# Forgetting and sliding heads alternate, gate projections in tiles of 256 columns beside both, and the residual gate applied to the out products

## The chip, the cores and the metric

The kernel is one program that runs on the 8 cores of one Trainium2 chip at once. The time is the device time of the slowest core, in microseconds (us). Each core has five engines with their own instruction queues: PE (TensorE: matmuls and transposes, with PEld for the weight loads), DVE (VectorE), ACT (ScalarE), POOL (GpSimd) and SP (SyncE, which issues every DMA here). Engines wait for each other through semaphores, and each runs its own instructions in the order in which they were written.

## The reference

One decoder layer over 2048 tokens of width 1024, in fp32. Cut to what matters:

```python
h = rms_norm(x, g_norm) * (1 + scale) + shift          # shift, scale, gate = c @ w_ada + b_ada
qa, ka, va, za, qb, kb, vb, fb, zb, ga, gb = split(h @ w_in)
y_a = (sliding_window(rope(qa), rope(ka), va, sinks) * silu(za)) @ w_o_swa   # 8 heads of 64, window 128
cum = cumsum(log_sigmoid(fb + b_f))
y_b = (forgetting(qb, kb, vb, cum) * silu(zb)) @ w_o_fox # 8 heads of 64, softmax(q k / 8 + cum_q - cum_k), causal
merged = sigmoid(ga) * y_a + sigmoid(gb) * y_b
x = x + gate * (merged @ w_out)
return rms_norm(x, g_final)
```

## The kernel before, in words

Each core owns two blocks of 128 tokens (c and c + 8). In the first stage, up to about 264 us, every core works out the keys and values of all 16 blocks of the forgetting branch and stores them in DRAM. Every fp32 product is made of three fp32r matmuls: hi times hi, hi times lo, lo times hi (`three`, L873 to L877).

Everything after that follows one list of steps, made by `second_stage` (L119 to L254). Each engine walks through the same list and picks out its own part of each step, so the list fixes the order on all five queues. The steps that matter here:

- **piece d, u, kk**: one eighth of a projection tile of 512 columns, 6 matmuls of 512 columns on PE (L1023). Tiles 0 to 3 are q and z of both branches; tiles 4 to 7 (`g0` to `g3`) are the columns of the two merge gates. A tile takes two PSUM banks, one for each token block; `tile_bank` (L290) says which. After its last piece **tile_out** copies it (ACT, L1349), and SP stores the gate tiles to DRAM (L743).
- **split u**: a weight unit of 512 KB is rounded to hi by ACT (`hi_unit`, L1206), the rest becomes lo on DVE and POOL (L577), and SP loads the unit three further on (L718) into the raw buffer that this frees.
- **score i, c**: scores of head i. A sliding (SWA) head has one such step, a forgetting (FOX) head six (L1070 to L1107); DVE takes their maxima (L1708, L1711). **exp i, c** is ACT's exponential of them (L1381, L1393), which frees the score bank.
- **turn_p i, g**: four transposes of probabilities on PE (L1121), copied as hi by ACT (L1403) and as lo by DVE (L1720). An SWA head has one, a FOX head six groups. **value i, g** multiplies them with the values (L1136, L1142, L1146). **head_out i** adds the halves of the value bank: two ACT copies and two POOL additions for a FOX head (L1413, L1417, L844, L850).
- **inverse i** scales the head's part of z by 1/denominator; **gate_heads j** multiplies a pair of heads with it and splits the product into hi and lo (L1752, L865, L867).
- **load_k h**, **load_v h**: SP loads 1.5 MB of keys (L704 to L706) and 1 MB of values (L712) of a FOX head, into two buffers each; `load_k` waits until the scores of head h - 2 are done.
- **gates**: ACT's sigmoid of the gate columns, read back from DRAM (**load_gates**, 2 MB). **y br, kt, half** are the branch projections, **merge** combines them, **turn_m** transposes the result, **out k, b** is the last projection.
- **weigh k**: DVE multiplies an `out` weight unit with the residual gate (`c_row`, L1782) before ACT rounds it. **residual**, **roots**, **normalize** are the end.

`HEADS` (L115) lists all SWA heads, then all FOX heads. The first loop of `second_stage` runs the 8 SWA heads, each with four pieces of the gate tiles. The second loop runs the FOX heads: in the loop of head i the six groups of i are turned and multiplied while the scores of head i + 1 are made, with nothing else beside. Its helper `turn` holds three groups back (`if len(waiting) > 2`, L191), so value i, g comes after turn i, g + 2. The transposes of the FOX loop go round three banks, and their hi and lo parts round four slots that lie in `h_own` (`pt_of`, L531); those of the SWA loop have one bank and two slots.

## Time and profile before

| | us |
|---|---|
| time, median of 3 runs | 528.85 (528.28 to 529.11) |
| time of the profiled execution | 527.15 |
| its span on the slowest core (core 4) | 525.3 |
| spans of the other cores | 515.3 to 523.6 |
| PE busy | 458.3 (87%) |
| DVE busy | 358.7 (68%) |
| ACT busy | 253.5 (48%) |
| POOL busy | 179.1 (34%) |

The span goes from the first to the last instruction of a core; the time of an execution has some 2 us around it. Busy time of PE is no proof of work at full rate: the ends of matmuls are modelled, and short gaps between them vanish. The distance from one start to the next is the better measure. "Releaser" is what ended an engine's idle time; "issue" stands where the profile shows none, and then a DMA is often behind it. The clock is TensorE's granted clock, 1.00 being 2.4 GHz and 0.50 being 1.2 GHz.

### The profile page before, as it was taken

Reading aid. Unit: us, or ns where it says so; the run is one execution under the profiler, and the core shown is the slowest. Engines: PE = TensorE matmul, PEld = TensorE weight load, DVE = VectorE, ACT = ScalarE, POOL = GpSimd, SP = SyncE. Lnnn points to the kernel's source line nnn. Section 1 sums busy time; section 2 is a strip of 40 time slices with the busy share of each in tenths; the row PEclk is TensorE's granted clock in tenths of the full one; section 3 lists DMA queues with packets and bytes.
Section 4 is the critical chain, followed back from the end, with each engine's and each line's share of the span. In section 5 each row is a group of like instructions: output and inputs, shape, how many; then the busy total and the mean of one; then the engine's idle time right before and its main releaser. Section 6 shows DMA issues by size and latency. Waiting matters only on the chain.

```text
span 525.3 us, 7601 instructions; the slowest of 8 cores (515.3 to 525.3 us)
## 1 busy us (share of the span) xinstructions
PE 458.3 (87%) x2626; PEld 383.2 (73%) x2630; DVE 358.7 (68%) x677; ACT 253.5 (48%) x481; POOL 179.1 (34%) x190
## 2 busy tenths in 40 slices
PE   2256699999999999999889999999967999999892
PEld 0135698999898989999667777767745767787662
DVE  1998776747777768764496545545665888747984
ACT  2223542515150514331554766565575988884432
POOL 3143431111111110231246745665412533258353
PEclk9977889999999999999989999999997999999998
DMA  7997459584668576544634453886788888823731
GB/s 210 315 329 240 148 153 224 134 256 129 179 182 258 148 217 168 154 117 111 189 132 153 139 166 115 226 249 209 239 205 250 282 248 283 304 80 121 245 116 80
DMA packets 54032, 101.12 MB, mean 192 GB/s; under 512 B 5781, under 2 KB 37973, under 8 KB 50134
## 3 DMA queue, kind: packets, MB, share of 16 engines
q1 hardware_dynamic: 53994, 100.63, 63.8%
q8 instruction: 21, 0.34, 0.3%
q14 instruction: 17, 0.14, 0.1%
HBM read 76.35 MB, written 24.26 MB: 192 GB/s over the span
## 4 chain that ended last, share of the span: by engine, by line
PE 53%; DVE 19%; DMA 9%; ACT 7%; issue 6%; POOL 3%; SPq 1%; ACTq 0%; DVEq 0%; POOLq 0%
PE ps L875 11%; PE ps L877 11%; PE ps L876 11%; PE ps L902 6%; DMA raw<-in_w_units 4%; DMA xt<-in_x_t 4%; DVE ada_w L1511 3%; DVE acc L1463 3%; PE ps L1121 3%; PE ps L903 3%; PE ps L1142 2%; ACT p L1393 2%; PE ps L1103 1%; ACT wd_hi L1212 1%; ACT h_own L1403 1%
## 5 line engine op out<-in xcount | busy, mean ns | idle before, releaser
L577 POOL TENSOR_TENSOR wd_lo<-raw,wd_hi 128x512 fp32r<-128x512 f32 (+1 forms) x44 | 71.7, 1630 | 73.3 <-ACT wd_hi L1212 72.5
L902 PE MATMUL ps<-h_ring,wk_hi 128*128 128x512 f32 x224 | 79.3, 397 | 2.2 <-DVE k_sum L1496 2.2
L806 POOL TENSOR_TENSOR k_lo<-k_sum,k_hi 128x256 fp32r<-128x256 f32 x32 | 23.4, 737 | 149.5 <-ACT k_hi L1247 149.5
L577 DVE TENSOR_TENSOR wd_lo<-raw,wd_hi 128x512 fp32r<-128x512 f32 x42 | 35.5, 847 | 47.8 <-ACT wd_hi L1212 47.5
L1212 ACT ACTIVATE wd_hi<-raw 128x1024 fp32r<-128x1024 f32 x44 | 46.3, 1056 | 44.2 <-PE ps L877 30.5
L875 PE MATMUL ps<-wv_hi,h_ring 128*128 128x264 f32 (+1 forms) x224 | 64.1, 286 | 0.7 <-DVE v_st L1506 0.7
L876 PE MATMUL ps<-wv_lo,h_ring 128*128 128x264 f32 (+1 forms) x224 | 63.2, 282 | 0.0
L877 PE MATMUL ps<-wv_hi,h_ring 128*128 128x264 f32 (+1 forms) x224 | 63.2, 282 | 0.0
L903 PE MATMUL ps<-h_ring,wk_lo 128*128 128x256 f32 x224 | 62.7, 280 | 0.0
L1247 ACT ACTIVATE k_hi<-k_sum 128x256 fp32r<-128x256 f32 x32 | 13.4, 417 | 101.4 <-DMA k_lo_rows<-k_lo 55.8
L875 PE MATMUL ps<-wd_hi,h_own 128*128 128x512 f32 (+1 forms) x144 | 58.1, 404 | 4.2 <-DVE wd_lo L577 3.5
L877 PE MATMUL ps<-wd_hi,h_own 128*128 128x512 f32 (+1 forms) x144 | 55.6, 386 | 0.0
L876 PE MATMUL ps<-wd_lo,h_own 128*128 128x512 f32 (+1 forms) x144 | 55.5, 385 | 0.0
L902 PEld LDWEIGHTS ps<-h_ring,wk_hi 128*128 128x128 f32 x224 | 42.0, 187 | 11.7 <-DVE k_sum L1496 2.5
L875 PEld LDWEIGHTS ps<-wv_hi,h_ring 128*128 128x128 f32 x224 | 42.2, 188 | 1.1 <-DVE v_st L1506 0.9
L1720 DVE TENSOR_TENSOR h_own<-ps,h_own 128x512 fp32r<-128x512 f32 x48 | 32.8, 687 | 14.5 <-ACT h_own L1403 14.3
L903 PEld LDWEIGHTS ps<-h_ring,wk_lo 128*128 128x128 f32 x224 | 42.3, 189 | 0.0
L1496 DVE TENSOR_REDUCE k_sum<-ps 128x256 f32<-128x512 f32 x32 | 21.6, 690 | 30.2 <-PE ps L903 29.4
L876 PEld LDWEIGHTS ps<-wv_lo,h_ring 128*128 128x128 f32 x224 | 42.2, 188 | 0.0
L877 PEld LDWEIGHTS ps<-wv_hi,h_ring 128*128 128x128 f32 x224 | 42.1, 188 | 0.0
L1121 PE MATMUL ps<-ident,p 128*128 128x128 f32 x224 | 34.2, 276 | 2.8 <-DVE h_own L1720 2.1
L1711 DVE TENSOR_REDUCE part_max<-ps 128x1 f32<-128x512 f32 x48 | 31.4, 682 | 7.5 <-PE ps L1106 7.0
(246 smaller groups left out, 1100.6 us busy)
## 6 DMA issues: line engine op xcount, KB each, us to landing
raw<-in_w_units SPq DMA_DIRECT2D x62, 512.0 KB, 5.0
ada_w<-in_ada_t SPq DMA_DIRECT2D x8, 1025.0 KB, 13.3
xt<-in_x_t SPq DMA_DIRECT2D x8, 1024.0 KB, 8.7
k_hi_twice<-k_hi SPq DMA_DIRECT2D x128, 64.0 KB, 2.4
v_parts<-v_st SPq DMA_DIRECT2D x16, 512.0 KB, 3.9
kA<-k_hi_twice SPq DMA_DIRECT2D x8, 1024.0 KB
v<-v_parts SPq DMA_DIRECT2D x8, 1024.0 KB, 7.0
k_lo_rows<-k_lo SPq DMA_DIRECT2D x32, 128.0 KB, 2.5
```

The costliest lines, as they stand in the source:

```text
L577: engine.tensor_tensor(lo[:, cols], raw_of(u)[:, cols], f32(hi[:, cols]), ALU.subtract).then_inc(done, 1)
L806: gp.tensor_tensor(k_lo[:, idx % 2, :], k_sum[:, idx % 2, :], f32(k_hi[:, idx % 2, :]), ALU.subtract).then_inc(k_lo_ready, 1)
L875: nc.tensor.matmul(o, hi, w_hi, start=begin, stop=False)
L876: nc.tensor.matmul(o, hi, w_lo, start=False, stop=False)
L877: return nc.tensor.matmul(o, lo, w_hi, start=False, stop=end)
L902: nc.tensor.matmul(o, wk_hi[:, k, cols], h[:, k, :], start=(k == 0), stop=False)
L903: return nc.tensor.matmul(o[:, 0:PT_], wk_lo[:, k, cols], h[:, k, 0:PT_], start=False, stop=(k == KT - 1))
L1121: last = nc.tensor.transpose(ps[:, turn_bank[key], s * P:(s + 1) * P], p[:, i % 2, a:a + P], ident[:])
L1212: nc.scalar.activation(unit_parts(u)[0], raw_of(u), ACT.Copy).then_inc(unit_hi, 1)
L1496: nc.vector.tensor_reduce(k_sum[:, idx % 2, :], src, AX.X, ALU.add).then_inc(k_summed, 1)
L1711: last = nc.vector.reduce_max(part_max[:, r, c:c + 1], bank, AX.X)
L1720: nc.vector.tensor_tensor(pt_of(n)[:, :, 1, :], ps[:, turn_bank[key], :].rearrange("p (s t) -> p s t", s=4), f32(pt_of(n)[:, :, 0, :]), AL ...
```

## The change

`HEADS` becomes SWA 0, 1, 2, then FOX f and SWA f + 3 in turn for f = 0 to 4, then FOX 5, 6, 7. There is one loop over the FOX heads. In the loop of head f the SWA head behind it ("side") is done too, and some pieces of the gate tiles.

```diff
-TILES = ("qb", "qa", "za", "zb", "g0", "g1", "g2", "g3")
+TILES = ("qb", "qa", "za", "zb")
+GATE_TILES = tuple(f"g{i}" for i in range(8))
...
+            if (d, n) == (2, 4):
+                order.append(("load_k", 0))
...
     def turn(i, g):
         order.append(("turn_p", i, g))
         waiting.append((i, g))
-        if len(waiting) > 2:
+        if len(waiting) > 1:
             value()
...
+    order.extend([("score", 0, 0), ("exp", 0, 0), ("load_v", 0)])
+    piece(2)
+    order.append(("score", 1, 0))
+    turn(0, 0)
+    order.extend([("inverse", 0), ("exp", 1, 0)])
+    piece(2)
+    order.append(("score", 2, 0))
+    turn(1, 0)
+    order.extend([("inverse", 1), ("exp", 2, 0), ("load_k", 1)])
+    order.extend([("score", f0, 0), ("score", f0, 1), ("score", f0, 2)])
+    piece(2)
+    order.extend([("exp", f0, 0), ("score", f0, 3)])
+    turn(2, 0)
+    order.extend([("inverse", 2), ("exp", f0, 1), ("score", f0, 4), ("score", f0, 5)])
+    piece(2)
+    gate()
+    order.extend([("exp", f0, 2), ("exp", f0, 3)])
+    piece(1)
...
+    beside_head = (5, 4, 4, 4, 3, 3, 0)
+    for f, count in enumerate(beside_head):
+        i, n = AT[FOX, f], AT[FOX, f + 1]
+        side = i + 1 if n > i + 1 else None
+        share = [count > 3, count > 0, count > 2, count > 4, count > 1]
+        if f + 2 < NH:
+            order.append(("load_k", f + 2))
         turn(i, 0)
+        if side:
+            order.append(("score", side, 0))
+        order.extend([("exp", i, 4), ("score", n, 0)])
+        piece(share[0])
         turn(i, 1)
+        order.extend([("load_v", f + 1), ("exp", i, 5), ("score", n, 1)])
+        if f == NH - 2:
+            order.append(("load_gates",))
+        if side:
+            order.append(("exp", side, 0))
+        piece(share[1])
         turn(i, 2)
+        order.extend([("score", n, 2), ("exp", n, 0), ("inverse", i)])
+        piece(share[2])
         turn(i, 3)
+        gate()
+        order.extend([("score", n, 3), ("exp", n, 1)])
+        if f >= NH - 2 - 1:
+            order.append(("split", U_OA + f - (NH - 3)))
+        turn(i, 4)
+        order.append(("score", n, 4))
+        piece(share[3])
+        turn(i, 5)
+        order.append(("score", n, 5))
+        if side:
+            turn(side, 0)
+            order.append(("inverse", side))
+        order.append(("exp", n, 2))
+        piece(share[4])
+        order.append(("exp", n, 3))
...
-    turn_bank = {x: (TURN, VALUE)[n % 2] if n < heads_from else TURN if n < fox_from else (TURN, TILE0, TILE0 + 1)[(n - fox_from) % 3]
-                 for x, n in turn_no.items()}
+    turn_bank = {x: (TURN, VALUE)[n % 2] if n < heads_from else (TURN, TILE0 + 1)[(n - heads_from) % 2] for x, n in turn_no.items()}
...
-    tile_bank = [TILE0, V_BANK, TILE0, V_BANK, TILE0, V_BANK, TILE0, TILE0]
+    tile_bank = [TILE0, V_BANK, TILE0, V_BANK] + [TILE0] * len(GATE_TILES)
...
         def pt_of(n):
-            if n < NH:
-                return pt[:, n % 2]
-            k = 2 * ((n - NH) % 4)
-            return h_own[:, k:k + 2, :].rearrange("p k (s a t) -> p (k s) a t", s=2, a=2)
+            return pt[:, n % 2]
...
+                            for kq in (k, k + 1):
+                                cols = slice(kk * CH + (kq - k) * PT_, kk * CH + (kq - k + 1) * PT_)
+                                for b in range(2):
+                                    last = three(ps[:, tile_bank[d], b * PT_:(b + 1) * PT_], h_own[:, kq, b * P:(b + 1) * P], h_own[:, kq, PT_ + b * P:PT_ + (b + 1) * P],
+                                                 wd_of(0, u)[:, cols], wd_of(1, u)[:, cols], kq == 0 and b == 0, kq == KT - 1 and b == 1)
...
                     elif step == "head_out":
-                        if kind == SWA:
...
-                            nc.vector.tensor_tensor(moved[mine, :], ps[mine, VALUE, :], moved[mine, :], ALU.add).then_inc(value_free, 1)
+                        nc.vector.tensor_reduce(head_rows[:].rearrange("p (b t) -> p b t", b=2), ps[:, VALUE, :].rearrange("p (b a t) -> p b t a", b=2, a=2),
+                                                AX.X, ALU.add).then_inc(value_free, 1)
...
-                    elif step == "weigh":
-                        nc.vector.tensor_tensor(raw_of(u), raw_of(u), c_row[:, 0:D], ALU.mult).then_inc(weighed, 1)
...
                         for n, cols in enumerate(RESIDUAL_PARTS[b]):
                             dv.wait_ge(out_half_done, 2 + b + n if b else 2)
-                            nc.vector.tensor_tensor(res[:, b, cols], out_products[:, cols], x_own[:, b, cols], ALU.add).then_inc(res_ready, 1)
+                            step_(nc.vector.tensor_tensor(res[:, b, cols], out_products[:, cols], c_row[:, cols], ALU.mult))
+                            nc.vector.tensor_tensor(res[:, b, cols], res[:, b, cols], x_own[:, b, cols], ALU.add).then_inc(res_ready, 1)
```

- The gate columns are 8 tiles of 256 columns with 2 weight units each. A piece is 12 matmuls of 256 columns in place of 6 of 512, 32 pieces in all as before. A tile has one bank, the same for all eight, and `tile_out` copies 512 elements in place of 1024; two staging buffers take the copies in turn.
- 9 pieces lie ahead of the FOX loops, 5, 4, 4, 4, 3, 3, 0 in them.
- Value i, g now comes right after turn i, g + 1; transposes go round two banks, and their hi and lo parts round two slots.
- `head_out` is the same for both kinds: one DVE reduction of the value bank to `head_rows`, one ACT copy of 64 x 256, one POOL addition of 64 x 256.
- `load_k` of head 0 moves up into tile 2, and `load_v` of head 0 to the first score. `load_gates` goes out in the loop of head 6 (before: in the loop of head 5). Maxima, denominators and their inverses get slots for each kind.
- The eight `weigh` steps go; `residual` multiplies the out products with `c_row` and then adds x.
- At the end of the heads one group fewer is turned ahead of the first `y` products.

## Rows read from the trace of the kernel before

**Rows 1.** Stretches: length, busy PE, PEld, DVE, ACT, POOL, clock, DMA, GB/s.
```profile
315.00:380.00 65.00, 63.13 (x297) 48.74 (x299) 36.83 (x71) 37.62 (x80) 38.03 (x44) 1.00 0.72 210
380.00:459.00 79.00, 68.72 (x398) 51.18 (x395) 60.23 (x126) 62.93 (x145) 24.00 (x36) 0.96 0.83 261
487.00:516.00 29.00, 26.57 (x116) 19.49 (x114) 24.85 (x26) 11.78 (x15) 12.33 (x8) 1.00 0.46 161
```

**Rows 2.** PE timeline, longest stop: start, us, line, operation, idle before.
```profile
396.57 0.76 PE L1103 MATMUL ps<-kA,qA_fox 128*128 128x512 f32 x1 [6.24 <-issue]
...
401.53 0.60 PE L1121 MATMUL ps<-ident,p 128*128 128x128 f32 x4
```

**Rows 3.** Timeline of SP's queue ahead of that stop.
```profile
381.42 0.46 SPq L704 DMA_DIRECT2D kA<-k_hi_twice  x1
...
383.31 0.82 SPq L712 DMA_DIRECT2D v<-v_parts  x1
```

**Rows 4.** The stretch of that stop, columns as in rows 1.
```profile
388.00:396.00 8.00, 1.72 (x12) 1.11 (x10) 2.50 (x8) 3.76 (x10) 0.87 (x3) 0.88 1.02 218
```

**Rows 5.** Waits of PE from 300 to 460 us on core 7: total, times, longest.
```profile
PE ps L1103 <- issue: 5.5, 1, 5.5
```

**Rows 6.** PE timeline through one FOX loop, fourth score to fourth score.
```profile
422.47 0.50 PE L1103 MATMUL ps<-kA,qA_fox 128*128 128x512 f32 x1
...
424.01 0.39 PE L1103 MATMUL ps<-kA,qA_fox 128*128 128x512 f32 x1
...
424.48 0.60 PE L1121 MATMUL ps<-ident,p 128*128 128x128 f32 x4
424.83 0.70 PE L1142 MATMUL ps<-h_own,v 128*128 128x512 f32 x2
425.38 0.60 PE L1121 MATMUL ps<-ident,p 128*128 128x128 f32 x4
...
427.21 0.71 PE L1146 MATMUL ps<-h_own,v 128*128 128x256 f32 x4
427.75 0.40 PE L1103 MATMUL ps<-kA,qA_fox 128*128 128x512 f32 x1
...
432.24 0.50 PE L1103 MATMUL ps<-kA,qA_fox 128*128 128x512 f32 x1
```

**Rows 7.** Timelines of ACT and DVE: copies of the group turned at 424.48.
```profile
425.12 0.60 ACT L1403 ACTIVATE h_own<-ps 128x512 fp32r<-128x512 f32 x1 [0.77 <-PE ps L1121]
...
426.11 0.67 DVE L1720 TENSOR_TENSOR h_own<-ps,h_own 128x512 fp32r<-128x512 f32 x1
```

**Rows 8.** Page, costliest groups: the rounding of a weight unit.
```profile
L1212 ACT ACTIVATE wd_hi<-raw 128x1024 fp32r<-128x1024 f32 x44 | 46.3, 1056 | 44.2 <-PE ps L877 30.5
```

**Rows 9.** PE timeline, first stage: first and last of thirteen 256-column matmuls in a row.
```profile
200.86 0.28 PE L875 MATMUL ps<-wv_hi,h_ring 128*128 128x256 f32 x1
...
202.28 0.28 PE L875 MATMUL ps<-wv_hi,h_ring 128*128 128x256 f32 x1
```

**Rows 10.** Chain in order of time, and PE's timeline: a weight unit that came late.
```profile
335.25 11.71 DMA raw<-in_w_units
...
349.55 0.44 PE L1154 MATMUL ps<-ident,z 128*128 128x128 f32 x2 [1.28 <-DVE pt L1720]
```

**Rows 11.** Page, DMA issues: line, count, KB each, median us to landing.
```profile
gates<-gate_rows SPq DMA_DIRECT2D x2, 1024.0 KB, 10.7
```

**Rows 12.** Timelines of PE and DVE: the last pair of heads, a weigh step.
```profile
483.33 0.50 PE L875 MATMUL ps<-h_own,az_hi 128*128 128x512 f32 x1 [1.20 <-POOL az_lo L867]
...
506.86 1.21 DVE L1782 TENSOR_TENSOR raw<-raw,c_row 128x1024 f32<-128x1024 f32 x1
...
506.99 0.49 PE L875 MATMUL ps<-wd_hi,mT_hi 128*128 128x512 f32 x1 [0.54 <-DVE wd_lo L577]
```

**Rows 13.** DVE timeline at the end: the additions of x, blocks 0 and 1.
```profile
513.30 1.23 DVE L1796 TENSOR_TENSOR res<-ps,x_own 128x1024 f32<-128x1024 f32 x1 [1.82 <-PE ps L877]
515.32 1.39 DVE L1796 TENSOR_TENSOR res<-ps,x_own 128x512 f32<-128x512 f32 x2 [0.80 <-PE ps L877]
```

More of the change, by code:

```diff
@@ L114, with units_of @@
 SWA, FOX = 0, 1
-HEADS = [(SWA, h) for h in range(NH)] + [(FOX, h) for h in range(NH)]
+HEADS = [(SWA, 0), (SWA, 1), (SWA, 2)] + [x for f in range(5) for x in ((FOX, f), (SWA, f + 3))] + [(FOX, f) for f in range(5, NH)]
+AT = {head: i for i, head in enumerate(HEADS)}
 GROUPS = {SWA: 1, FOX: 6}
+def units_of(d):
+    n = len(TILES)
+    return range(U_TILE + 4 * d, U_TILE + 4 * d + 4) if d < n else range(U_GATE + 2 * (d - n), U_GATE + 2 * (d - n) + 2)
 def second_stage():
@@ L123, in tile_steps @@
     def tile_steps(d):
-        return [[("piece", d, u, kk)] + ([("tile_out", d)] if (u, kk) == (3, 1) else [])
-                + ([("split", U_TILE + 4 * d + u + WD)] if kk and 4 * d + u + WD < 4 * len(TILES) else [])
-                for u in range(4) for kk in range(2)]
+        units = units_of(d)
+        return [[("piece", d, n, kk)] + ([("tile_out", d)] if (u, kk) == (units[-1], 1) else [])
+                + ([("split", u + WD)] if kk and u + WD < U_OA else [])
+                for n, u in enumerate(units) for kk in range(2)]
     beside = {
@@ L134, in second_stage @@
     }
-    for d in range(4):
+    for d in range(len(TILES)):
         for n, g in enumerate(tile_steps(d)):
@@ L190, in turn, with gate @@
         waiting.append((i, g))
-        if len(waiting) > 2:
+        if len(waiting) > 1:
             value()
-    for i in range(NH, last):
-        if i + 2 <= last:
-            order.append(("load_k", i + 2 - NH))
+    def gate():
+        if due:
+            order.append(("gate_heads", due.pop(0)))
+    f0 = AT[FOX, 0]
+    order.extend([("score", 0, 0), ("exp", 0, 0), ("load_v", 0)])
[3 more added lines that the diff above has]
+    order.extend([("inverse", 0), ("exp", 1, 0)])
@@ new lines, in second_stage @@
+    piece(2)
[11 more added lines that the diff above has]
+    piece(1)
+    last = AT[FOX, NH - 1]
+    beside_head = (5, 4, 4, 4, 3, 3, 0)
@@ L252, in second_stage @@
     order.extend([("residual", 0), ("residual", 1), ("roots",), ("normalize",)])
-    assert not pieces
+    assert not pieces and not due and not waiting
     return order
@@ L473, in build @@
         k_rope = sem("window_keys_turned_by_position")
-        g_stored = sem("gate_tile_stored")
+        g_stored = [sem(f"gate_tile_stored{i}") for i in range(2)]
         k_loaded = [sem(f"k_loaded{i}") for i in range(2)]
@@ L701, in load_k @@
                     if h >= 2:
-                        sp.wait_ge(s_done, score_no["score", NH + h - 2, 5] + 1)
+                        sp.wait_ge(s_done, score_no["score", AT[FOX, h - 2], 5] + 1)
                     sp.dma_start(f32(kA[:, h % 2, :]), k_twice_d[h].rearrange("a r t -> (a r) t")).then_inc(k_loaded[h % 2], 16)
@@ L709, in load_v @@
                     if h >= 2:
-                        sp.wait_ge(used_p, value_no["value", NH + h - 2, 5] + 1)
+                        sp.wait_ge(used_p, value_no["value", AT[FOX, h - 2], 5] + 1)
                     sp.dma_start(f32(v[:, h % 2]), vd[h]).then_inc(v_loaded[h % 2], 16)
@@ L734, in _ @@
                     elif step == "load_gates":
-                        sp.wait_ge(used_p, value_no["value", NH - 1, 0] + 1)
-                        sp.wait_ge(g_stored, 4 * 16)
+                        sp.wait_ge(s_done, score_no["score", AT[SWA, NH - 1], 0] + 1)
+                        for i in range(2):
+                            sp.wait_ge(g_stored[i], 16 * len(GATE_TILES) // 2)
                         for b in range(2):
@@ L807, in _ @@
                 for step, *what in order:
+                    key = (step, *what)
                     if step == "split":
```

249 lines of the change are left out of this document (107 added, 142 removed).

## The prediction

> **What bounds the kernel now.** I read the stretches of the engines first, then the waits of PE, then PE's timeline where a wait or a gap stood, and last the queues of ACT, DVE and SP around those places. The stretches [rows 1] show three regimes. In the loop of the sliding heads PE is busy 63.13 of 65 us at clock 1.00, with four pieces of a gate tile beside each head: there is little to win. In the loop of the forgetting heads PE drops to 68.72 of 79 us, while DVE (60.23) and ACT (62.93) are at their fullest and the DMA share is 0.83. From 487 us on PE has 26.57 of 29, with DVE at 24.85. So the stretch to look at is 380 to 459.
>
> Two things are lost there. The first is one stop of 6.24 us, released by "issue" [rows 2]. PE stands ahead of the first score of FOX head 2, which waits for its keys. SP sent them at 381.42 and the values of head 1 behind them at 383.31 [rows 3]; the keys are used from 396.57, 15.2 us later. In that stretch the DMA share is 1.02 at only 218 GB/s, and the mean granted clock is 0.88 [rows 4]. After the stop PE is slow: from 396.57 to 401.53 [rows 2] it does four score steps, a mask, a turn and a value group. At full rate a score step takes 0.47 us (424.01 to 424.48), a turn 0.35 (424.48 to 424.83), a value group 0.55 (424.83 to 425.38) [rows 6] and a mask some 0.06, so 2.84 us against 4.96, 2.1 more. The stop costs core 4 8.3 us. It is no accident of one core: core 7 has 5.5 us of it [rows 5].
>
> The second is latency. A FOX loop takes 432.24 - 422.47 = 9.77 us [rows 6]. PE's own work in it is 6 score steps (2.82), 6 turns (2.10), 6 value groups (3.27, the four-matmul kind at 0.54 from 427.21 to 427.75) and two masks (0.12), 8.31. So in each of the 7 loops PE waits 1.46 us in small gaps for ACT and DVE to copy a turned group, 10.2 in all.
>
> **The change, part by part.** The sum is made against the profiled execution, 527.15 us (a span of 525.3 and 1.85 around it). That is 1.7 below the median of 528.85; the difference that I find is taken off the median.
>
> *Keys and values (A).* The keys of head f + 2 are still sent at the start of loop f, but a loop with pieces now lasts up to 17 us in place of 9.8. The stop should go: -8.3. Should another core then be the slowest, -6.5.
>
> *FOX loops (B).* From the start of a turn to the value group that reads it the chain is 0.64 us until ACT starts (424.48 to 425.12), 0.60 on ACT and 0.67 on DVE, 1.91 at least; in that row DVE was busy until 426.11 and it came to 2.30 [rows 6, 7]. Before, two more turns stood between. Now value g comes right behind turn g + 1, so PE covers only a turn (0.35), a value group (0.55), a score step (0.47) and the next turn (0.35), 1.72, unless a piece of 1.4 us stands there too. By `share`, groups without a piece ("bare") are 1 in loop 0, 2 in each of loops 1 to 3, 3 in each of 4 and 5, and all 6 in loop 6: 19. A bare group misses 0.2 us by the clean chain, 0.6 by the row, and up to 0.9 if one more copy or maximum is queued ahead. I take 0.45, since half of the bare groups follow a piece: 8.6. In loops 4 to 6 the first group is bare as well and pays extra: ACT may first round a unit (1.06 [rows 8]), and DVE's reduction for `head_out` (as long as its copy, 0.67) must free the value bank, 0.7 to 1.7 each. I take 1.15: 3.4. The loops then lose 12.0 us against 10.2 before: +1.8, between -4.3 (0.2 and 0.7) and +12.0 (0.9 and 1.7). The SWA head inside a loop adds work that was there before. Two banks for the turns add a wait only where `gate_heads` takes one of them, inside the 0.45.
>
> *Ahead of the loops (C).* The wait of 1.28 us behind a unit that took 11.71 us to land [rows 10] goes, since the keys of head 0, sent beside it, move up. New is the single bank of the gate tiles: where one tile's last piece meets the next one's first (once, with only `gate_heads` between) PE waits for ACT's copy of 128 x 512, some 0.9 us by the chain up to ACT's end in rows 7, and then for the exponentials behind a rounding: +1.1. Net -0.2, between -1.3 and +1.5. SP's queue: `load_k` 0 stands in tile 2 behind a unit and ahead of the next. If its 1.5 MB hold that one up as in rows 10, the pieces wait: +0.5, between 0 and 4.
>
> *Width (D).* 384 matmuls of 256 columns for 192 of 512. Twelve of 256 take 202.28 - 200.86 = 1.42 us, 0.118 each [rows 9]; of 512, 0.235 [rows 6]. So 45.4 for 45.1 us: +0.3. The upper bound is the spacing of four 256-column matmuls of a value group, 0.135: +6.7. I take the first, as it too changes its weights at every matmul of a long row. The Trainium skill speaks against narrow tiles here (TensorEngine Tiling (Array Packing), Instruction Overhead): each matmul has about 60 cycles on top. At 2.4 GHz that would be an estimated 4.8 us for 192 more. The trace disagrees: two matmuls of 256 take what one of 512 takes.
>
> *End of the heads (E).* One group fewer is turned ahead of the first `y`, so the last exponentials are less covered: +0.4, 0 to 1.5. The 2 MB of gates took 10.7 us to land [rows 11] and now go out one loop later, behind the store of the last tile, with some 11 us until ACT asks: +0.5, 0 to 3. On SP only late fetches stand behind that.
>
> *Last pair (F).* PE waits 1.20 us for az_lo [rows 12]. Of two ACT copies and two POOL additions, one each is left, and one DVE reduction is added; the chain is over 1 us shorter: -1.2 (0 to -1.2).
>
> *Residual gate (G).* Eight DVE steps of 1.21 us go; they stood in front of the rounding and lo of each `out` unit. Three waits of PE behind lo parts, 0.54 [rows 12] and two smaller, with two slivers, make 1.6. Next late would be the loads. -1.6, 0 to -2. At the end the cover is gone: block 0's addition starts at 513.30 and takes 1.23, then block 1's halves take 1.39 from 515.32 [rows 13]. With a product before each addition, block 0 ends at 515.8, 0.45 past PE's end, and block 1 costs 1.3 more; nothing hides it, and roots, squares and stores stand behind: +1.7, 1.3 to 2.0.
>
> Sum: -8.3 + 1.8 - 0.2 + 0.5 + 0.3 + 0.9 - 1.2 - 1.6 + 1.7 = -6.1. The profiled execution would be 521.05, the median 522.75, say 522.8.
>
> **The rivals.**
> Slower: two slots and two banks tie PE to ACT and DVE in every bare group. For it: DVE and ACT are already at 76 and 80% in this stretch [rows 1], and the copies get SWA work and roundings queued ahead. Against it: 17 us loops leave each engine over 3 us of slack. At 0.9 us per bare group the loops lose 20.6, 8.6 more than taken: 531.4. It decides once a bare group costs over 0.77 us.
>
> Hardly any change: the stop comes back at another place, because a loop with four pieces moves 2.5 MB of keys and values, 1 MB of units and 0.25 MB of a stored tile, some 3.9 MB in 17 us, 230 GB/s, while the stop itself ran at 218 with share 1.02 [rows 4]. Against it: 261 GB/s held over the whole stretch at 0.83 [rows 1]. With core 7's 5.5 us [rows 5]: 528.3. The Trainium skill (DMA: Bandwidth & Descriptors, Specifications) has some 358 GB/s for a core's share of HBM; by that there would be room, but no row here comes near it.
>
> Better: the pieces hide nearly all, 0.2 and 0.7 in B, so 6.1 less: 516.7.
>
> Width: the pieces run at 0.135 us a matmul, 6.4 more: 529.2. Rows 9 speak against it.
>
> **How the numbers follow.** Forecast 0.50 (519.5 to 526.5), better 0.15, stop comes back 0.13 (526 to 531), slower 0.17 (528.5 to 533), width 0.03, none of these 0.02. The predicted time is 522.8. The range goes from 516 to 531 and leaves out some 0.15. About 0.2% (1.1 us) is what a measurement can tell from no change. Faster by more: 0.50 + 0.15 and half of the returning stop, 0.71. Within: 0.07, from the stop and the width. Slower: 0.22.
>
> **What would show it.** A: no wait of PE on "issue" over 2 us between the first FOX score and the last, keys landing over 3 us ahead of use. B: starts of successive turns; bare groups some 0.45 us longer than 1.37, loops 1 to 3 near 17.5 us, loop 6 near 12. D: pieces of 1.42 us. F and G: no wait on az_lo, no PE gap over 0.3 between 490 and the end, and the last addition some 1.7 us behind PE's last matmul's old distance. It is wrong if PE waits on ACT or DVE inside groups that have a piece, or if a loop's keys come late.

## The result: 3.7% slower, and the profile after

The changed kernel takes 548.13 us (median of 4 runs, 545.75 to 551.45), beside 528.98 for the kernel before on the same chip (528.28 to 532.53): a ratio of 1.0368, with a 95% interval from 1.0318 to 1.0418. The forecast was 522.8, with a range up to 531. The profiled execution took 545.75 us, with a span of 543.6 on core 3.

To see where the time went I cut the span of every core at four points and took the mean over the 8 cores: the last key product of the first stage, the first sliding score, the last value group of two matmuls, the first `turn_m`. All later tables use these stages.

| us, mean of 8 cores | to last key product | tiles | heads | end of heads | tail | span |
|---|---|---|---|---|---|---|
| before | 237.7 | 70.3 | 157.8 | 17.0 | 38.4 | 521.2 |
| after | 238.8 | 72.8 | 170.4 | 17.7 | 38.7 | 538.4 |

The code of the first column is unchanged, and it differs by a microsecond or two from kernel to kernel. Of the other +16.1 us, 12.6 lie in the heads and 2.5 in the tiles.

The waits of PE on core 3 from 255 to 545 us: total, times, longest.

```profile
PE ps L1160 <- ACT p L1433: 9.2, 7, 1.9
PE ps L904 <- DVE wd_lo L608: 5.4, 3, 2.9
PE ps L1142 <- ACT p L1433: 3.1, 3, 2.3
PE ps L1160 <- DVE pt L1752: 2.5, 6, 1.4
...
PE ps L904 <- issue: 1.9, 2, 1.2
```

The stop of 6.24 us [rows 2] is gone: the longest wait on "issue" is 1.2 (over all cores 1.7, on core 5, in the tail). In its place stands the first line, turns (L1160) that wait for exponentials (L1433). In PE's timeline it comes back at every loop with a sliding head:

```profile
384.10 0.63 PE L1160 MATMUL ps<-ident,p 128*128 128x128 f32 x4 [1.41 <-ACT p L1433]
...
401.45 0.28 PE L906 MATMUL ps<-wd_hi,h_own 128*128 128x256 f32 x1
403.14 0.63 PE L1160 MATMUL ps<-ident,p 128*128 128x128 f32 x4 [1.41 <-ACT p L1433]
...
422.17 0.63 PE L1160 MATMUL ps<-ident,p 128*128 128x128 f32 x4 [1.41 <-ACT p L1433]
```

A loop takes 403.14 - 384.10 = 19.04 us, where the forecast had 17.5. The stretches of these loops (columns as in rows 1) show no full engine:

```profile
384.10:403.14 19.04, 17.41 (x118) 14.62 (x118) 13.38 (x27) 12.58 (x30) 7.26 (x11) 1.00 0.70 208
403.14:422.17 19.03, 17.40 (x118) 14.61 (x118) 13.38 (x27) 12.57 (x30) 7.25 (x10) 1.00 0.65 208
```

DVE is busy 13.38 of 19.03 us, ACT 12.57, so load alone doesn't explain the loop; the order in the queues may. ACT's timeline ahead of the turn at 403.14, and then DVE's:

```profile
399.82 0.60 ACT L1441 ACTIVATE pt<-ps 128x512 fp32r<-128x512 f32 x1 [1.02 <-PE ps L1160]
401.77 0.41 ACT L1449 ACTIVATE moved<-head_rows 64x256 f32<-64x256 f32 x1 [1.36 <-DVE head_rows L1777]
402.21 0.69 ACT L1433 ACTIVATE p<-ps,neg_m 128x512 f32<-128x512 f32 x1
```

```profile
399.44 0.68 DVE L1743 TENSOR_REDUCE part_max<-ps 128x1 f32<-128x512 f32 x1
400.15 0.16 DVE L1747 TENSOR_REDUCE neg_m<-part_max 128x1 f32<-128x4 f32 x1
400.45 0.69 DVE L1752 TENSOR_TENSOR pt<-ps,pt 128x512 fp32r<-128x512 f32 x1
401.06 0.68 DVE L1777 TENSOR_REDUCE head_rows<-ps 128x256 f32<-128x512 f32 x1
```

ACT has copied the sliding head's turn by 400.42. Next in its queue is its part of `head_out` of the FOX head (L1449), which reads `head_rows`, and DVE reaches that reduction only behind a maximum and a lo part, at 401.06. The exponential behind it (L1433) had its maximum at 400.31 and could have run right behind the copy of the turn; it runs at 402.21, and PE's next turn needs its result. ACT's waits from 330 to 490 us on core 3:

```profile
ACT pt L1441 <- PE ps L1160: 21.8, 25, 2.9
ACT moved L1449 <- DVE head_rows L1777: 21.6, 15, 2.6
```

The theory now: **ACT's in-order queue**. One short copy that waits 1.4 us for DVE holds up exponentials that were ready. The rival is the forecast's own: the **narrow pipeline** (one group held back, two slots, two banks).

### The profile page after: what moved, and what is told of

Its sections match the earlier page's. It is cut to its first block, busy times and chain, and to the rows that moved or that the text cites. A ratio compares the mean times of both kernels' runs of the same rounds, so it can differ in the third digit from the quotient of the medians.

```text
span 543.6 us, 8000 instructions; the slowest of 8 cores (532.7 to 543.6 us)
## 1 busy us (share of the span) xinstructions
PE 465.1 (86%) x2822; PEld 399.3 (73%) x2822; DVE 355.8 (65%) x680; ACT 247.2 (45%) x477; POOL 169.4 (31%) x182
## 4 chain that ended last, share of the span: by engine, by line
PE 32%; issue 17%; DVE 15%; DMA 15%; ACT 8%; SPq 8%; POOL 3%; ACTq 0%; DVEq 0%; POOLq 0%
PE ps L904 7%; SPq L683 7%; DMA k_lo_rows<-k_lo 7%; PE ps L906 6%; PE ps L905 6%; PE ps L1160 3%; ACT wd_hi L1248 3%; DMA raw<-in_w_values 3%; DMA ada_w<-in_ada_t 3%; DMA raw<-in_w_units 2%; PE ps L1181 2%; DVE ada_w L1543 2%; DVE wd_lo L608 2%; DVE pt L1752 2%; ACT pt L1441 2%
## 5 line engine op out<-in xcount | busy, mean ns | idle before, releaser
L608 POOL TENSOR_TENSOR wd_lo<-raw,wd_hi 128x512 fp32r<-128x512 f32 (+1 forms) x44 | 73.1, 1662 | 98.9 <-ACT wd_hi L1248 98.1
L608 DVE TENSOR_TENSOR wd_lo<-raw,wd_hi 128x512 fp32r<-128x512 f32 x42 | 33.6, 802 | 63.6 <-ACT wd_hi L1248 63.4
L904 PE MATMUL ps<-wd_hi,h_own 128*128 128x256 f32 (+1 forms) x208 | 69.8, 336 | 6.0 <-DVE wd_lo L608 5.4
L906 PE MATMUL ps<-wd_hi,h_own 128*128 128x256 f32 (+1 forms) x208 | 67.1, 322 | 0.0
L905 PE MATMUL ps<-wd_lo,h_own 128*128 128x256 f32 (+1 forms) x208 | 67.0, 322 | 0.0
L1752 DVE TENSOR_TENSOR pt<-ps,pt 128x512 fp32r<-128x512 f32 x56 | 38.5, 689 | 24.8 <-ACT pt L1441 24.1
L904 PEld LDWEIGHTS ps<-wd_hi,h_own 128*128 128x128 f32 x208 | 40.6, 195 | 11.5 <-DVE wd_lo L608 3.9
L1441 ACT ACTIVATE pt<-ps 128x512 fp32r<-128x512 f32 x56 | 33.2, 595 | 22.4 <-PE ps L1160 21.8
L904 PEld LDWEIGHTS ps<-wv_hi,h_ring 128*128 128x128 f32 x224 | 42.2, 188 | 1.5 <-DVE v_st L1538 1.4
L905 PEld LDWEIGHTS ps<-wd_lo,h_own 128*128 128x128 f32 x208 | 40.8, 196 | 2.8
L906 PEld LDWEIGHTS ps<-wd_hi,h_own 128*128 128x128 f32 x208 | 40.4, 194 | 3.2
```

The lines of the kernel that those rows point to most:

```text
L608: engine.tensor_tensor(lo[:, cols], raw_of(u)[:, cols], f32(hi[:, cols]), ALU.subtract).then_inc(done, 1)
L904: nc.tensor.matmul(o, hi, w_hi, start=begin, stop=False)
L905: nc.tensor.matmul(o, hi, w_lo, start=False, stop=False)
L906: return nc.tensor.matmul(o, lo, w_hi, start=False, stop=end)
L1441: nc.scalar.activation(pt_of(n)[:, :, 0, :], ps[:, turn_bank[key], :].rearrange("p (s t) -> p s t", s=4), ACT.Copy).then_inc(turn_act, 1)
L1752: nc.vector.tensor_tensor(pt_of(n)[:, :, 1, :], ps[:, turn_bank[key], :].rearrange("p (s t) -> p s t", s=4), f32(pt_of(n)[:, :, 0, :]), AL ...
```

## The experiments

Each ratio is to the kernel before, measured on the same chip beside that kernel. Of two ratios whose intervals overlap, the difference isn't shown. The stages of one kernel move by a microsecond or so between executions: the heads, whose code is the same in both, take 157.8 us in the kernel before and 156.6 in `gate_alone`.

### One part of the change on the kernel before

`gate_alone`: the eight `weigh` steps go, and `residual` multiplies first, as in the diff above.

> The kernel before with the residual gate moved to the out products, and nothing else of the change. My forecast priced the part at -1.6 us (eight DVE multiplications of weight units gone) and +1.7 us (a product ahead of each addition at the end). If both hold, this kernel takes the time of before within 1 us, and all of the +19 us of the change lies elsewhere. If a hidden cost lies here, it is slower by over 2 us.

Measured: 527.74 us, ratio 1.0011 (0.9976 to 1.0045). The part costs nothing that the interval of 0.35% to either side would show, and the +19 us lie elsewhere.

`shallow`: the narrow pipeline on the kernel before.

```diff
-        if len(waiting) > 2:
+        if len(waiting) > 1:
...
-(TURN, TILE0, TILE0 + 1)[(n - fox_from) % 3]
+(TURN, TILE0 + 1)[(n - fox_from) % 2]
...
-            k = 2 * ((n - NH) % 4)
+            k = 2 * ((n - NH) % 2)
```

> The kernel before with the change's narrow pipeline alone: two groups held back become one, four slots two, three banks two. Heads keep their order, no piece stands beside the FOX heads, so all 42 groups are bare. If the narrow pipeline is the main cost (rival), a group loses 0.45 us or more: 42 x 0.45 = 19 us slower, and the pieces of the change would have hidden the better half. If a copy costs what the clean chain gives (0.2 us), it is 8 us slower. The theory of ACT's queue (exponentials behind a copy that waits for DVE's reduction) expects no wait of the turn ahead of score 5's exponential here, since the old head_out stands behind the last value group in both.

Measured: 537.78 us, 1.0213 (1.0149 to 1.0276). The heads grow by 4.1 us (157.8 to 161.9), the end of the heads by 6.3 (17.0 to 23.3), which nobody had expected. On core 6 PE waits 3.50 us there for the lo part of a late unit, and then the granted clock is 0.50, so that matmuls start 0.43 us apart and not 0.235:

```profile
491.71 0.77 PE L875 MATMUL ps<-h_own,az_hi 128*128 128x512 f32 x1 [3.50 <-DVE h_own L577]
```

```profile
491.70:497.00 5.30, 5.29 (x13) 4.15 (x14) 3.87 (x5) 0.00 (x0) 1.00 (x1) 0.50 0.59 186
```

The same value group two loops apart gives the period of a FOX loop, PE's timeline on core 6:

```profile
427.97 0.74 PE L1146 MATMUL ps<-h_own,v 128*128 128x256 f32 x4 [0.55 <-DVE h_own L1720]
...
449.93 0.74 PE L1146 MATMUL ps<-h_own,v 128*128 128x256 f32 x4 [0.55 <-DVE h_own L1720]
```

Two loops take 21.96 us, one 10.98, against 9.77 [rows 6]. That is 1.21 us more than before, 0.20 for each of the six bare groups. The forecast counted otherwise, against PE's own work of 8.31 us: so counted a loop misses 2.67 us, 0.45 for each group, and that is the size that I had taken. The 19 us of my expectation forgot that the kernel before already misses 1.46 us in each loop. Seven loops of 1.21 us would be 8.5; the heads grow by less, in part because PE waits less ahead of the first score of head 2: 2.1 us on the mean of the cores, where it was 3.7 before.

`v1_early`: on the kernel before, the values of head 1 are sent one loop earlier.

```diff
-{1: [("load_k", 0)], 3: [("load_v", 0)], 5: [("load_k", 1)]}
+{1: [("load_k", 0)], 3: [("load_v", 0)], 5: [("load_k", 1)], 6: [("load_v", 1)]}
...
-        order.extend([("load_v", i + 1 - NH), ("exp", i + 1, 0), ("score", i + 1, 2), ("score", i + 1, 3)])
+        order.extend([("load_v", i + 1 - NH)] * (i > NH) + [("exp", i + 1, 0), ("score", i + 1, 2), ("score", i + 1, 3)])
```

> The kernel before with the values of FOX head 1 sent one step earlier, in the sliding loop of head 6, and not behind the keys of head 2: SP then sends 1.5 MB at that point and not 2.5 MB in a row. My forecast put the stop ahead of FOX head 2's scores at 8.3 us on core 4. If the stop is a matter of what SP sent close together, it shrinks and the kernel is 3 to 8 us faster than before. If the transfers are bound by their sum over the stretch, the stop stays and the time is that of before within 1 us.

Measured: 529.79 us, 0.999 (0.9953 to 1.0027). The stop stays; the longest wait of PE on core 6 is

```profile
PE ps L1103 <- issue: 5.3, 1, 5.3
```

so the values sent right behind the keys don't make it. The sum of the transfers in this stretch remains as a cause, but no run varies it, so it isn't shown. Where the loops are longer the wait is shorter (`shallow`, 1.2 us more for a loop) or gone (the change, over 7 us more).

### ACT's queue

`pool_moves`: the changed kernel, and POOL makes the copy that ACT made.

```diff
+                        gp.wait_ge(value_free, i + 1)
+                        gp.tensor_copy(moved[mine, :], head_rows[other, :]).then_inc(moved_ready, 1)
...
-                        nc.scalar.activation(moved[mine, :], head_rows[other, :], ACT.Copy).then_inc(moved_ready, 1)
```

> The changed kernel, but POOL and not ACT copies the half of head_rows, so that ACT no longer waits for DVE's reduction ahead of its exponentials. If ACT's queue is the cause (16 waits of 1.4 us on average, 23 us of ACT's time, in six loops the next turn of PE waits 1.41 us), the change's time falls by 6 to 10 us. If the narrow pipeline is the cause (copies of groups one turn away), the turn's wait goes but moves into the next groups, and the time falls by less than 2 us.

Measured: 529.64 us, 1.0055 (1.0022 to 1.0087), so 3.1% less than the changed kernel's ratio. The heads fall from 170.4 to 156.3 us. PE's timeline on core 3, one loop:

```profile
374.81 0.60 PE L1162 MATMUL ps<-ident,p 128*128 128x128 f32 x4
...
392.19 0.60 PE L1162 MATMUL ps<-ident,p 128*128 128x128 f32 x4
```

17.38 us in place of 19.04, and the turns at both ends wait for nothing. ACT's exponential now stands right behind the copy of the turn:

```profile
390.49 0.60 ACT L1443 ACTIVATE pt<-ps 128x512 fp32r<-128x512 f32 x1 [1.02 <-PE ps L1162]
391.01 0.69 ACT L1435 ACTIVATE p<-ps,neg_m 128x512 f32<-128x512 f32 x1
```

More is won than the 6 to 10 us expected. On core 3 the stretch of the heads shrinks by 15.5 us: 4.8 ahead of loop 1, 7.8 in loops 1 to 6 (105.44 to 97.63), 2.9 behind them. Each place had a copy of `head_out` ahead of an exponential.

`pool_idle`: the same, and ACT makes a copy of that size that waits for nothing.

```diff
+                    elif step == "head_out":
+                        nc.scalar.activation(idle[0:HD, :], qA_fox[HD:P, 0, :], ACT.Copy)
```

> The kernel with POOL's copy, and in addition ACT makes a copy of the same size (64 x 256) at the same place of its queue, from a tile that has long been ready, so that it works but doesn't wait; its result isn't used. If the 16 us that POOL's copy won are the wait, this kernel takes the time of POOL's copy alone within 1.5 us. If they are ACT's work, it gives back 16 x 0.41 = 6.6 us or more.

Measured: 532.54 us, 1.0096 (1.0065 to 1.0128). ACT's copy, its exponential, and PE's turn on core 6:

```profile
394.35 0.41 ACT L1446 ACTIVATE idle<-qA_fox 64x256 f32<-64x256 f32 x1
394.77 0.69 ACT L1436 ACTIVATE p<-ps,neg_m 128x512 f32<-128x512 f32 x1
```

```profile
377.99 0.63 PE L1163 MATMUL ps<-ident,p 128*128 128x128 f32 x4
...
395.70 0.63 PE L1163 MATMUL ps<-ident,p 128*128 128x128 f32 x4
```

A loop takes 17.71 us, 0.3 more than with POOL's copy alone and 1.3 less than in the changed kernel. By the ratios the copy's work costs some 0.4% (2 us), which the overlapping intervals don't show, and its wait the other 2.7% (14 us), which they do; by the heads stage, 159.7 us against 156.3 and 170.4, they cost 3.4 and 10.7. So the wait is the larger part by far, and I take 11 to 14 us for it; the work isn't quite free, as the expectation for a pure wait had it.

`exp_first`: the changed kernel, with the third exponential ahead of the sliding head's turn.

```diff
+        order.append(("exp", n, 2))
         if side:
             turn(side, 0)
             order.append(("inverse", side))
-        order.append(("exp", n, 2))
```

> The changed kernel with the third exponential of the next FOX head put ahead of the side head's turn and head_out in the list, so ACT does it before it waits for DVE's reduction. ACT's queue as cause: the 1.41 us ahead of turn (n, 0) in five or six loops goes, 6 to 8 us faster. The rival (narrow pipeline): the copy of the side head's turn now waits 0.7 us for this exponential, and the value group behind it is late by as much, so within 2 us of the changed kernel.

Measured: 544.37 us, 1.0351 (1.0283 to 1.0419), not told apart from the changed kernel. My expectation for the queue was wrong: the wait moved. ACT, DVE and PE on core 1:

```profile
376.70 0.69 ACT L1433 ACTIVATE p<-ps,neg_m 128x512 f32<-128x512 f32 x1 [1.55 <-DVE neg_m L1747]
377.29 0.19 ACT L1433 ACTIVATION_READ_ACCUMULATOR p<-ps,neg_m 128x1 f32 x1
377.38 0.59 ACT L1441 ACTIVATE pt<-ps 128x512 fp32r<-128x512 f32 x1
```

```profile
378.00 0.69 DVE L1752 TENSOR_TENSOR pt<-ps,pt 128x512 fp32r<-128x512 f32 x1 [1.33 <-ACT pt L1441]
378.61 0.68 DVE L1777 TENSOR_REDUCE head_rows<-ps 128x256 f32<-128x512 f32 x1
```

```profile
379.35 0.74 PE L1175 MATMUL ps<-pt,wv 128*128 128x256 f32 x4 [0.82 <-DVE head_rows L1777]
```

Now the exponential waits 1.55 us for its maximum, and the copy of the turn behind it is late; DVE's lo part waits for that, the reduction for DVE, and PE for the value bank. A loop takes 18.9 us (372.42 to 391.32). Two steps that wait for different things stand in one queue, and swapping them only changes which one is late.

`old_head`: the changed kernel, with the head's halves added in the old sliding form: ACT copies a half of the value bank, DVE adds the other, POOL adds the blocks' parts.

```diff
-                        act.wait_ge(value_free, i + 1)
+                        act.wait_ge(used_p, value_no["value", i, GROUPS[kind] - 1] + 1)
...
-                        nc.scalar.activation(moved[mine, :], head_rows[other, :], ACT.Copy).then_inc(moved_ready, 1)
+                        nc.scalar.activation(moved[mine, :], ps[other, VALUE, :], ACT.Copy).then_inc(moved_ready, 1)
```

> The changed kernel with head_out undone to the form that the sliding heads had before, for both kinds: ACT copies one half of the value bank (0.59 us) behind PE's value group, DVE adds the other half and frees the bank, POOL adds the two blocks' parts. If what costs is that ACT waits for DVE's reduction (1.36 us in row, DVE busy with a maximum and a lo part before it), most of POOL's gain comes back: 8 to 14 us faster than the changed kernel. If it is enough that any part of head_out stands in ACT's queue between the copy of the side head's turn and the next exponential, ACT now waits for PE's value group instead, and the time stays within 4 us of the changed kernel.

Measured: 535.50 us, 1.0164 (1.0113 to 1.0215). Two thirds of POOL's gain (2.0 of 3.1%) come back although ACT's copy is longer, and a loop takes 17.88 us (379.32 to 397.20):

```profile
379.32 0.63 PE L1160 MATMUL ps<-ident,p 128*128 128x128 f32 x4 [0.25 <-ACT p L1433]
...
397.20 0.63 PE L1160 MATMUL ps<-ident,p 128*128 128x128 f32 x4 [0.26 <-ACT p L1433]
```

So it is the new `head_out`, in which ACT waits for DVE, and not the alternation of the heads, that costs most.

### Depth, keys and the tail

`pool_deeper` and `deeper`: a third slot for turned groups, in `az_hi` and `az_lo` of the last two pairs and, from loop 6, in `h_own`; with POOL's copy and with ACT's.

```diff
-        if len(waiting) > 1:
+        if len(waiting) > 2:
...
-                        if n >= 2:
-                            act.wait_ge(used_p, n - 1)
+                        if n >= 3:
+                            act.wait_ge(used_p, n - 2)
```

> The changed kernel with POOL's copy and a third slot for the copies of turned groups, so that two groups are held back as before; the turns still have two banks. With POOL's copy alone, PE's gaps over 0.3 us between turn and value group or score and turn add up to some 12 us on core 3 (1.15, 3 x 0.22, 1.38, 0.79, 1.04, 1.88, 1.10 named). If the narrow pipeline makes them, 4 to 9 us go. If the two banks or DVE's queue make them, the gaps ahead of turns stay (1.38, 1.88) and under 3 us go.

> The changed kernel with ACT's copy left as it is, and a third slot with two groups held back. With POOL's copy the third slot won 0.9%. If the two causes are separate, it wins about as much here, 4 to 6 us against the changed kernel. If ACT's queue is the bound of a loop, more groups in hand hide ACT's wait too, and over 8 us are won; or ACT's wait for DVE's reduction only moves with it, and under 2 us are won.

Measured: 526.11 us, 0.9946 (0.9912 to 0.9979), and 537.45 us, 1.0186 (1.0148 to 1.0225). So the third slot wins 1.1% with POOL's copy and 1.8% with ACT's, some 9.6 us. I had expected 4 to 6 us with ACT's copy if the two causes were separate, and over 8 if more groups in hand also hid ACT's wait; it came out as the second. Where it wins differs: the end of the heads falls by 2.3 us in both (17.8 to 15.4, 17.7 to 15.4); the heads fall by 0.5 (156.3 to 155.8) and by 3.2 (170.4 to 167.2). The middle loops hardly gain, though. On core 7 of `deeper` ACT still waits 1.35 us for DVE's reduction, twice in a loop, and PE's waits stand in another place:

```profile
397.64 0.66 PE L1165 MATMUL ps<-ident,p 128*128 128x128 f32 x4 [0.53 <-DVE az_all L1757]
...
412.74 0.39 PE L909 MATMUL ps<-wd_hi,h_own 128*128 128x256 f32 x1 [0.85 <-ACT g_st L1391]
416.52 0.65 PE L1165 MATMUL ps<-ident,p 128*128 128x128 f32 x4 [0.54 <-DVE pt L1757]
```

That is 18.88 us for a loop, against 19.04. In which loops the 3.2 us were won isn't worked out.

`pool_k0`, `pool_split`: POOL's copy, and the keys of head 0 sent later (the diff), or in two parts, 1 MB behind the sixth piece of tile 1 and 0.5 MB where they were.

```diff
-            if (d, n) == (2, 4):
-                order.append(("load_k", 0))
...
-    order.extend([("score", 0, 0), ("exp", 0, 0), ("load_v", 0)])
+    order.extend([("score", 0, 0), ("exp", 0, 0), ("load_k", 0), ("load_v", 0)])
```

> The changed kernel with POOL's copy, and the keys of FOX head 0 sent at the first sliding score and not in tile 2. Theory: in tile 2 the keys delay a weight unit and PE waits 2.4 us for it (mean over the cores 1.7 us more from last key product to first score than before). Then this stretch is 1.5 to 2.5 us shorter. Rival: the keys come late for the first FOX score, 11.3 us behind the first sliding score, where 1 MB of values is sent too; at 15 us to landing PE would wait 3 us there, so the sum is slower by 1 us.

> The changed kernel with POOL's copy, and the 1.5 MB of head 0's keys sent in two parts: 1 MB in tile 1, where the DMA share is 0.4 to 0.5, and the rest in tile 2. If the wait of 2.4 us in tile 2 is a matter of how much is sent in a row ahead of a unit, it goes: 1.5 to 2.5 us faster than with POOL's copy alone. If any key traffic in the tiles delays a unit, the wait moves to tile 1 and the time is the same within 1 us.

Measured: 536.72 us, 1.0125 (1.0074 to 1.0176), and 531.81 us, 1.004 (1.0012 to 1.0069). By the intervals neither ratio is told apart from POOL's copy alone (1.0022 to 1.0087); the stages say more. Sent later, the tiles take 70.4 us in place of 72.0, as expected, but the first FOX score comes 15.3 us behind the first sliding one in place of 11.3, with this wait on core 3:

```profile
PE ps L1142 <- issue: 4.2, 1, 4.2
```

and the heads take 7.3 us more (156.3 to 163.6), of which 3.3 lie behind that score and aren't explained. Sent in two parts, no change is shown: the tiles still take 72.0 us.

`deeper_early`, `deeper_both`: with POOL's copy and the third slot; in loops 5 and 6, which have no sliding head, the scores of the next head stand earlier (the diff's first part); the second kernel also spreads the keys over tiles 2 and 3 (its second part).

```diff
+        order.extend([("exp", n, 0), ("score", n, 2)])
         turn(i, 2)
+        order.extend([("score", n, 3), ("exp", n, 1), ("inverse", i)])
...
+        order.append(("score", n, 4))
         turn(i, 3)
...
+        order.append(("score", n, 5))
         turn(i, 4)
+        order.append(("exp", n, 2))
...
+            if d == 2 and n % 2:
+                order.append(("load_ka", n // 2))
+            if (d, n) == (3, 1):
+                order.append(("load_kb",))
```

> The kernel with POOL's copy and a third slot, and in the loops without a sliding head (5 and 6) the fourth to sixth scores of the next head stand one turn earlier, and its third exponential behind turn 4, as in the kernel before. In that kernel PE waits 0.81 and 2.18 us for the exponential at the ends of these two loops. If the place of the last score is the cause, both go: 2 to 3 us faster. If ACT's queue is full there anyway, they move to other turns and under 1 us is won.

> The same, and the 1.5 MB of head 0's keys spread over tiles 2 and 3 in four parts of 256 KB behind one weight unit each, and a last one of 0.5 MB. If the keys in a row delay a unit (72 to 72.7 us from last key product to first sliding score against 70.3 before), this stretch goes back to 70.3: 1.5 to 2.5 us faster than without. If it is their sum, no change. With both it should be the fastest of all, 1.3% under the kernel before.

Measured: 524.18 us, 0.9928 (0.9893 to 0.9963), and 523.55 us, 0.9943 (0.9906 to 0.9979). With the earlier scores PE's waits of 0.81 and 2.18 us for exponentials at the ends of loops 5 and 6 are gone, one of 0.4 is left, and the heads take 1.5 us less (155.8 to 154.3); in the time the gain isn't shown. With spread keys the tiles are back at 70.3 us. The heads are then 1.0 longer (155.3), which is no more than executions differ. Both kernels are faster than the kernel before; which of them is the faster isn't shown.

`both_weigh`, `both_port`: on `deeper_both`, the gate back on the weight units; and (the diff) POOL's multiplication of block 0 behind DVE's last addition.

```diff
-                        gp.wait_ge(res_ready, 1 if b == 0 else 3)
+                        gp.wait_ge(res_ready, 3)
```

> The same kernel with the residual gate back on the out weight units, as before the change. The gate alone on the kernel before made no difference (1.0011). If it makes none either in this order, the time is that of the kernel with both repairs within 1 us. If the end (DVE's last addition 3.5 us later behind PE's last product) costs more than the eight multiplications, this kernel is 1 to 2 us faster.

> The fastest kernel so far (POOL's copy, third slot, earlier scores in the last loops, keys spread), but POOL multiplies block 0 with the final gain only after DVE's last addition. In the changed kernel DVE's first addition of block 1, SBUF to SBUF, takes 2.43 us and the second 0.69; POOL's multiplication of 2.35 us runs beside the first alone. If DVE waits for POOL there, this addition takes 0.7 us, and DVE's last addition ends 1.7 us earlier; POOL then ends at most 0.7 us after the inverse root, so the kernel is up to 1 us faster. If the 2.43 us have another cause, the addition stays at 2.4 us and the kernel gets slower by 1 us.

Measured: 525.63 us, 0.9972 (0.9946 to 0.9998), and 522.95 us, 0.992 (0.9888 to 0.9951); neither is told apart from `deeper_both`. With the gate on the units the end of the heads takes 1.6 us more (15.5 to 17.1), and the tail is the same (38.3 and 38.2). The tail of the changed kernel, DVE on core 3, and POOL beside it:

```profile
530.75 0.69 DVE L1825 TENSOR_TENSOR res<-ps,c_row 128x512 f32<-128x512 f32 x1
531.47 2.43 DVE L1826 TENSOR_TENSOR res<-res,x_own 128x512 f32<-128x512 f32 x1
533.83 0.68 DVE L1825 TENSOR_TENSOR res<-ps,c_row 128x512 f32<-128x512 f32 x1
534.54 0.69 DVE L1826 TENSOR_TENSOR res<-res,x_own 128x512 f32<-128x512 f32 x1
```

```profile
531.01 2.35 POOL L852 TENSOR_TENSOR gates<-res,gf_row 128x1024 f32<-128x1024 f32 x1 [5.65 <-DVE res L1826]
```

and of `both_port`, core 2:

```profile
509.73 0.69 DVE L1841 TENSOR_TENSOR res<-res,x_own 128x512 f32<-128x512 f32 x1
510.34 0.68 DVE L1840 TENSOR_TENSOR res<-ps,c_row 128x512 f32<-128x512 f32 x1
511.06 0.69 DVE L1841 TENSOR_TENSOR res<-res,x_own 128x512 f32<-128x512 f32 x1
...
512.26 2.31 DVE L1848 TENSOR_SCALAR fin<-squared 128x2 f32<-128x2 f32 x1
514.61 1.18 DVE L1851 SCALAR_TENSOR_TENSOR fin<-squared,fin 128x1 f32<-128x1 f32 x1
```

```profile
511.92 3.85 POOL L873 TENSOR_TENSOR gates<-res,gf_row 128x1024 f32<-128x1024 f32 x2 [9.21 <-DVE res L1841]
```

The addition takes 0.69 us once POOL is quiet, so POOL was the cause; but now DVE's operations on two columns and on one take 2.31 and 1.18 beside POOL's 3.85 (in the changed kernel 1.23 beside a shorter one of 1.58, and 0.16 behind it), and nothing is won. They end at 514.57 and 515.79, and POOL's two multiplications end at 514.55 and 515.77; on every core the second of them ends 0.02 us behind POOL. So they last until POOL's multiplication is done.

| us, mean of 8 cores | ratio | tiles | heads | end of heads | tail |
|---|---|---|---|---|---|
| changed kernel | 1.0368 | 72.8 | 170.4 | 17.7 | 38.7 |
| old_head | 1.0164 | 72.2 | 161.7 | 17.7 | 38.5 |
| pool_idle | 1.0096 | 71.1 | 159.7 | 17.8 | 38.3 |
| pool_moves | 1.0055 | 72.0 | 156.3 | 17.8 | 38.4 |
| pool_deeper | 0.9946 | 72.7 | 155.8 | 15.4 | 38.8 |
| deeper_early | 0.9928 | 72.5 | 154.3 | 15.4 | 38.5 |
| deeper_both | 0.9943 | 70.3 | 155.3 | 15.5 | 38.3 |
| both_port | 0.9920 | 70.2 | 155.6 | 15.5 | 38.7 |

## Why the prediction was wrong

The forecast was 522.8, from a sum of -6.1; the time was 548.13. By the slowest core of the profiled executions, core 4 before and core 3 after:

| us | to last key product | tiles | heads | end of heads | tail | span |
|---|---|---|---|---|---|---|
| before, core 4 | 238.5 | 71.3 | 161.0 | 16.9 | 37.6 | 525.3 |
| forecast for it | 0 | +0.5 | -5.5 (A to E) | -1.2 (F) | +0.1 (G) | -6.1 |
| after, core 3 | 242.0 | 74.1 | 171.4 | 17.7 | 38.4 | 543.6 |
| pool_moves, core 3 | 240.0 | 73.2 | 155.9 | 17.8 | 38.4 | 525.3 |

The miss of 24.4 us in these spans is 15.9 in the heads, 2.3 in the tiles, 2.0 at the end of the heads, 0.7 in the tail, and 3.5 ahead of the tiles, where the code is the same and cores and executions differ. With ACT's copy on POOL the heads take 155.9 us, where 161.0 - 5.5 = 155.5 was forecast: this one copy is nearly the whole miss there, by `pool_idle` about three quarters its wait and the rest its work. It isn't the whole miss in the time: with POOL's copy the ratio is 1.0055, and the forecast was 0.989, so some 9 of the 25 us stay. By the table they lie outside the heads, and the narrow pipeline makes a part of them (`pool_deeper` wins 1.1%).

- **Keys and values (A): held.** No stop: between the first FOX score and the last, PE has no wait on "issue" on any core. v1_early shows that the values sent with the keys weren't its cause. The rival that it comes back elsewhere fell; loops 1 to 4 run at share 0.65 to 0.71. The size holds for core 4, the slowest. On the six cores with such a wait on "issue" it was 2.8 to 6.2 us, and the heads' mean over all cores falls by 1.5 us only with POOL's copy (157.8 to 156.3), where the slowest core gains 5.1.
- **FOX loops (B): failed, and this is most of the miss.** The step priced a bare group by the chain from turn to value group, and `head_out` only as a reduction that must free the value bank in loops 4 to 6. It never followed `head_out` into ACT's queue, where the change puts a wait for DVE's reduction ahead of the exponential that PE's next turn needs. The text says what is queued behind a rounding and behind the bank, but not what is queued behind this copy. That wait cost 11 to 14 us (`pool_idle` against the changed kernel), and it struck the groups called covered: a piece of 1.42 us stands ahead of the turn at 403.14, and PE still waits 1.41. With the wait away, B's loops are what the step had: 17.4 us for loops 1 to 3 (forecast 17.5) and 455.02 - 442.38 = 12.64 for loop 6 (forecast 12). The size of a bare group was right: in `shallow` a loop of six misses 2.67 us against PE's own work, 0.45 for each.
- **Ahead of the loops (C): one term small, one missing, one too low.** The wait for the gate tile's copy is 0.37 us for the 1.1 taken. At 336.74 a score waits 2.30 us for an exponential behind ACT's copies of `head_out`, the same cause as in B: with POOL's copy it waits 0.35. The keys in tile 2 cost 2.38 us on core 3 (a piece at 311.48 waits for its lo part; the unit took 9.07 us to land), within the 0 to 4 and above the 0.5: with the keys spread, in `deeper_both`, the longest wait for a lo part in tiles 2 and 3 is 1.57, on one core, and `pool_k0` has its tiles at 70.4.
- **Width (D): held.** Twelve matmuls of 256 columns take 1.42 us, and the rival of 0.135 us each fell.
- **End of the heads (E): one term too low, one not seen.** The first turn of the last head waits 1.88 us for its exponential (470.52), where I had 0.4; with the earlier scores of `deeper_early` the heads take 1.5 us less. Of the 0.5 for the gates nothing is seen: no wait for them stands on PE.
- **Last pair (F): the wait went, the time didn't.** No wait of 1.20 us on az_lo is left. But a value group of the last head waits 1.20 for DVE's lo part (489.54), and the stage grew by 0.8 on the slowest core. This is the narrow pipeline, whose price I had put in the loops alone: the third slot takes 2.3 us off this stage in both orders.
- **Residual gate (G): near in sum, by two wrong sizes.** On core 4 of `gate_alone` PE's last product starts 25.4 us behind the first `turn_m`, before 27.9: 2.5 won where I had 1.6. But DVE's last addition ends 4.6 us behind PE's last product (530.65 to 535.23) where it was 1.1 (515.59 to 516.71): 3.5 lost where I had 1.7, as the first of the block's additions takes 2.43 us beside POOL. That is 1.0 us lost in all for the +0.1 of the sum, and by the ratio of `gate_alone` no difference.

The rival "slower" named the right engines and the wrong mechanism: its price was 0.9 us for every bare group from two slots and two banks, and `shallow` gives 0.45. The narrow pipeline does cost, but at the end of the heads, where that rival had nothing. No rival had a wait of one engine for another that holds up ready work behind it.

The Trainium skill has the rule that the tail needed (SBUF — State Buffer, Who interferes with whom): a VectorE instruction with two inputs in SBUF contends with a GpSimd instruction that reads SBUF. The trace agrees: 2.43 us beside POOL, 0.69 without, and the product that reads PSUM stays at 0.68. Before the change, the additions read PSUM and x, 1.39 us for two beside POOL's 4.05.

## What to carry to other kernels

When a step is given a new form, follow each engine's part of it into that engine's queue, and ask two things there: what does it wait for now, and what ready work stands behind it. A copy of 0.41 us that waits for another engine cost over 10 us in all, at 16 places of the list, most of them in loops in which DVE was busy 70% and ACT 66% of the time; moving it to the engine with nothing urgent behind it was worth more than any new order of the list. Such a wait doesn't show in a busy share or in a chain that is followed for one group alone, and a piece of PE work ahead of the consumer covers it only if the whole queue fits under it.

## What was not expected of the hardware

- DVE's addition of 128 x 512 from SBUF to SBUF takes 2.43 us while POOL multiplies in SBUF and 0.69 when it doesn't. Its end, 533.90, lies 0.54 us behind POOL's (533.36), about its own length, so it seems to have waited for POOL and not to have run slowly beside it. DVE's small operations in `both_port`, which end with POOL's, fit that.
- With 1 MB of values sent some 8 us ahead of the keys and not right behind them, the stop of up to 5.3 us stayed.
